# Two small matmuls on zeros for each tile of x in the opening of a decoder trunk on eight cores

## The chip, the cores and the metric

The kernel runs on one Trainium2 chip, on all 8 of its cores, in one launch. Every core does the same work on its own rows, without traffic to the others. The time is that of the slowest core on the device, in microseconds. Cores 0 to 3 are one die of the chip and cores 4 to 7 the other.

## What is computed

One step of a decoder layer: an RMS norm, an input projection that feeds four mixers (pooling, a Conformer convolution, a spatial gating unit, a short gated convolution), an output projection, a residual, a second norm and a squared-ReLU MLP. All in float32; the model width is 1024, the MLP width 4096, 2048 prompt rows and 8 x 4 sample rows.

```python
def decoder_layer(x, ...):
    h = rms_norm(x, g_mix_pre)
    z = h @ w_in
    y_a, nb_pool = pool_mixer(z[..., :gw], ...)
    y_b, nb_conv = conformer_conv(z[..., gw:3 * gw], ...)
    y_c, v_rows = chunk_spatial_gating(z[..., 3 * gw:5 * gw], ...)
    y_d, nb_short = short_gated_conv(z[..., 5 * gw:], ...)
    o = jnp.concatenate([y_a, y_b, y_c, y_d], axis=-1) @ w_out
    x = x + rms_norm(o, g_mix_post)
    f = rms_norm(x, g_ffn_pre)
    f = jnp.square(jax.nn.relu(f @ w_up)) @ w_down
    x = x + rms_norm(f, g_ffn_post)
    return x, nb_pool, nb_conv, nb_short, v_rows
```

## The kernel before

Each core has 256 prompt rows with 30 rows ahead of them for the convolutions, and 4 sample rows: 290 columns (`NX`), 260 of them its own (`NTK`). Activations lie with channels on the partitions, in 8 tiles of 128 channels (`K`). A weight matrix is cut into chunks of 128 output channels, each 8 tiles of 128x128. There are 16 chunks of the input projection, 8 of the output projection, 32 of the up and 32 of the down projection, in this order.

Most chunks are multiplied in three parts (`three`, lines 854 to 856): the weights and the activations are each split into a part that the fast fp32r format holds (`w_hi`, `xg_hi`) and a rest (`w_lo`, `xg_lo`), and hi x hi, hi x lo and lo x hi are added up in PSUM. ScalarE makes `w_hi`, and VectorE, or GpSimd for chunks 5 to 23, makes `w_lo`. The first four chunks (`NATIVE`) are not split: as soon as a tile of x has landed and VectorE has scaled it into `y`, TensorE multiplies it with their raw f32 weights (line 921). That is the raw stage: for each of 8 tiles `k`, four matmuls into four PSUM banks (two of `gate`, two of `p`), 32 in all. Each plain f32 matmul leaves two records in the trace.

TensorE's order is the order in which the code is written. Ahead of the raw stage it runs 13 warm-up matmuls on the constant tile `rms_ones` (line 903), while the first tiles of x are on their way. In the tiles 6 and 7, counted from zero, the sum of squares (line 887) and the spread of the root to all partitions (line 896, into `side[1]`) stand between the raw matmuls. Behind the raw stage come chunks 4 to 15 of the input projection, with the mixers' own small matmuls between them, the output projection with the norm of the convolution, the norm, the up and the down projection, and the last norm.

`v_sb` is a tile of 3 x 256 columns for the gating unit's normalisation. GpSimd zeroes its third part, `v_sb[:, NCH, :]`, at the start as the sixth of its setup steps, each of which raises `pool_init` by one; ScalarE writes into it far behind the raw stage.

Of the kernel before, what the change touches and what calls it, by code (L numbers as in the profile page):

```python
# [22 lines left out]
P = 128  # L23
# [11 lines left out]
NCH = NPR // P  # L35
# [23 lines left out]
NATIVE = 4  # L59
# [8 lines left out]
Y_STEPS = [slice(0, 2), slice(2, 4), slice(4, 6), slice(6, 7), slice(7, 8)]  # L68
NBLK = 3
STAT, VAR = 300, 320  # L70

FIRST_UP = 3

# [9 lines left out]
def build_program():  # L83
    nc = bass.Bass("TRN2", target_bir_lowering=False)
    PE, DVE, SC, GP = nc.tensor, nc.vector, nc.scalar, nc.gpsimd
# [23 lines left out]
    def sb(name, shape, dt=F32, to=es):  # L109
        return to.enter_context(nc.sbuf_tensor(name, shape, dt))  # L110

    def sem(name):
        return es.enter_context(nc.semaphore(name))
# [37 lines left out]
    v_sb, v_n = sb("v_sb", [P, NCH + 1, GW], to=p1), sb("v_n", [P, NCH + 1, GW], to=p1)  # L151
# [17 lines left out]
    side = [es.enter_context(nc.psum_tensor(f"side{i}", [P, 512], F32)) for i in range(2)]  # L169
# [7 lines left out]
    pool_init, sguw_causal = sem("pool_init"), sem("sguw_causal")  # L177
# [52 lines left out]
    def psum(name, i):  # L230
        return bank[OUT[name, i] % NBANK]
# [28 lines left out]
    def raw_chunk(c):  # L260
        return raw_pair(c // 2)[:, :, c % 2 * P:(c % 2 + 1) * P]
# [31 lines left out]
    with es, nc.Block() as block:  # L293
# [558 lines left out]
        def _(pe):  # L852
# [22 lines left out]
            def in_projection(c, name, t, n0):  # L875
                pe.wait_ge(*lo_turn(c))
                wait_bank(pe, name, t)
                weight_chunk(c, psum(name, t)[:, 0:NX - n0], xg_hi[:, :, n0:NX], xg_lo[:, :, n0:NX])

            def mean_square(squares, first, done=None):  # L880

                for b, (block, _) in enumerate(blocks(squares.shape[1])):
                    mm = PE.matmul(side[0][:, STAT + b:STAT + b + 1], squares[:, block], rms_ones[:, 0:1],  # L887
                                   start=first and b == 0, stop=done is not None and b == NBLK - 1)
                if done is not None:
                    mm.then_inc(done, 1)  # L890

            def spread(n, root_inv, done):

                pe.wait_ge(root_inv, 1)
                for b, (_, new) in enumerate(blocks(n)):
                    mm = PE.matmul(side[1][:, new], root[:, b:b + 1].broadcast_to([P, P]), ident[:, P - (new.stop - new.start):P],  # L896
                                   start=True, stop=True)
                mm.then_inc(done, 1)

            def keep_warm(n, to=side[0]):  # L900

                for _ in range(n):
                    PE.matmul(to[:, 0:P], rms_ones[:, :], rms_ones[:, :], start=True, stop=True)  # L903
# [2 lines left out]
            pe.wait_ge(pool_init, 2)  # L906
            keep_warm(WARM[0])

            for k in range(K):
                pe.wait_ge(xg_ready, k + 1)  # L910
                for c in range(NATIVE):
                    if k == 0 and c == T:
                        pe.wait_ge(second_in, 16)
                    if k == K - 2 and c == NATIVE - 1:
                        pe.wait_ge(x_sum, K - 1)
                        mean_square(sq_sum[:, :], True, x_ms)
                    if k == K - 1 and c == 1:
                        pe.wait_ge(pool_init, 8)
                        spread(NX, x_r, x_spread)
                    out = psum("gate", c) if c < T else psum("p", c - T)  # L920
                    last = PE.matmul(out[:, 0:NX], raw_chunk(c)[:, k, :], y[:, k, :], start=(k == 0), stop=(k == K - 1))  # L921
                    if k == K - 1:
                        last.then_inc(chunk_done, 1)
            for t in range(T):
                in_projection(4 + t, "v", t, HC)
            for t in range(T):
# [4 lines left out]
            for i in range(NCH + 1):  # L931
                n = P if i < NCH else NSM
                wait_bank(pe, "rows", i)
                for t in range(T):
                    last = PE.matmul(psum("rows", i)[0:n, t * P:(t + 1) * P], v_rows[:, t, i * P:i * P + n], centre[:, :],  # L935
                                     start=True, stop=True)
# [18 lines left out]
            for t in range(T):  # L955
                wait_bank(pe, "gating", t)
                out = psum("gating", t)
                for h in range(2):
                    a, hd = h * HEAD, 2 * t + h
                    w = slice(hd * HEAD, (hd + 1) * HEAD)  # L960
                    for i in range(NCH):
                        PE.matmul(out[a:a + HEAD, i * P:(i + 1) * P], v_n[:, i, w], sguw[:, hd, :], start=True, stop=True)  # L962
                    last = PE.matmul(out[a:a + HEAD, NPR:NTK], v_n[0:NSM, NCH, w], sguw[0:NSM, hd, 0:NSM],
                                     start=True, stop=True)
# [84 lines left out]
            for k in range(K):  # L1049
                pe.wait_ge(x1_hi, k + 1)  # L1050
                for i in range(FIRST_UP):
                    for w in (w_hi, w_lo):
                        PE.matmul(psum("up", i)[:, 0:NTK], w[:, (UP0 + i) % NSLOT, k, :], xg_hi[:, k, HC:NX],  # L1053
                                  start=k == 0 and w is w_hi, stop=False)
                pe.wait_ge(x1_lo, k + 1)
                for i in range(FIRST_UP):
                    last = PE.matmul(psum("up", i)[:, 0:NTK], w_hi[:, (UP0 + i) % NSLOT, k, :], xg_lo[:, k, HC:NX],
                                     start=False, stop=k == K - 1)
# [8 lines left out]
            for m in range(K):  # L1067
                wait_bank(pe, "f", m)
                for q in range(Q):
                    c = DN0 + Q * m + q  # L1070
# [93 lines left out]
```

## Time and profile before

| what | us |
|---|---|
| median of 3 runs | 319.24 (317.77 to 319.33) |
| the profiled execution | 319.71 |
| its span, core 6 (slowest) | 318.1 |
| TensorE matmul busy | 303.1 (95%) |
| VectorE busy | 172.0 (54%) |
| ScalarE busy | 149.2 (47%) |
| GpSimd busy | 75.8 (24%) |

The profile is of one execution; times in its rows are microseconds from the start of the span. PE is TensorE's matmuls, PEld its weight loads, DVE VectorE, ACT ScalarE, POOL GpSimd. PEclk and the clock by core are the granted TensorE clock as a share of full speed. Matmuls are pipelined: a record's own duration is longer than the step from one to the next, so steps are taken from stretches. Some matmul records can be missing.

### The profile page before, as it was taken

To read this page: it belongs to the slowest core of one execution; us is meant where nothing else is said; L and a number is where in the kernel's file an instruction comes from. 1 tells how busy PE (TensorE), PEld (TensorE's weight loads), DVE (VectorE), ACT (ScalarE), POOL (GpSimd) and SP (SyncE) were. 2 spreads that over 40 slices of the span, in tenths; PEclk is the share of its full clock that TensorE was granted. 3 is DMA by queue.
4 is the path that set the end of the run, shared out by engine and by line. 5 is a ranking of instruction groups with operands and counts; after the bars stand their busy time and mean duration, and the time that the engine had idled before them with its cause. 6 is when DMAs were issued, how large, how long until landed. Compare 5 with 4: busy or idle time off the path is not lost.

```text
span 318.1 us, 6427 instructions; the slowest of 8 cores (315.8 to 318.1 us)
## 1 busy us (share of the span) xinstructions
PE 303.1 (95%) x2274; PEld 295.9 (93%) x2274; DVE 172.0 (54%) x304; ACT 149.2 (47%) x260; POOL 75.8 (24%) x71
## 2 busy tenths in 40 slices
PE   8999999999999999999999999999999999999930
PEld 8779999999999999999999999999999999999930
DVE  1436887772449582896656667674443553430051
ACT  3448359524574343795555556463443344420010
POOL 2527967997956050000000000000000000000000
PEclk9888888888888688888888999999999999999985
DMA  6999950343556930699757666669759554000016
GB/s 163 276 335 284 338 177 5 130 132 134 170 121 114 306 100 2 150 261 261 190 148 167 169 185 182 182 185 227 216 133 234 163 149 117 2 2 0 2 35 99
DMA packets 31518, 49.68 MB, mean 156 GB/s; under 512 B 3576, under 2 KB 27648, under 8 KB 28800
## 3 DMA queue, kind: packets, MB, share of 16 engines
q1 hardware_dynamic: 31488, 49.28, 56.2%
q8 instruction: 19, 0.31, 0.4%
q14 instruction: 11, 0.09, 0.1%
HBM read 48.11 MB, written 1.17 MB: 155 GB/s over the span
## 4 chain that ended last, share of the span: by engine, by line
PE 92%; DVE 3%; issue 2%; DVEq 0%; POOL 0%; ACT 0%; ACTq 0%; POOLq 0%
PE bank L854 26%; PE bank L856 26%; PE bank L855 26%; PE bank L921 6%; PE side L903 2%; PE side L887 1%; PE side L896 1%; PE bank L962 1%; DVE xg_lo L781 1%; DVE xsq L843 1%; DVE first_sb L791 1%; DVE xsq L786 1%; PE bank L935 1%; PE bank L1053 1%; PE side L997 0%
## 5 line engine op out<-in xcount | busy, mean ns | idle before, releaser
L854 PE MATMUL bank<-xg_hi,w_hi 128*128 128x260 f32 (+2 forms) x328 | 98.4, 300 | 0.0
L856 PE MATMUL bank<-xg_hi,w_lo 128*128 128x260 f32 (+2 forms) x328 | 97.7, 298 | 0.0
L855 PE MATMUL bank<-xg_lo,w_hi 128*128 128x260 f32 (+2 forms) x328 | 97.5, 297 | 0.0
L856 PE MATMUL bank<-u_hi,w_lo 128*128 128x260 f32 x256 | 72.3, 283 | 0.0
L854 PE MATMUL bank<-u_hi,w_hi 128*128 128x260 f32 x256 | 72.3, 282 | 0.0
L855 PE MATMUL bank<-u_lo,w_hi 128*128 128x260 f32 x256 | 72.1, 282 | 0.0
L854 PEld LDWEIGHTS bank<-xg_hi,w_hi 128*128 128x128 f32 x328 | 68.3, 208 | 0.4 <-issue 0.3
L855 PEld LDWEIGHTS bank<-xg_lo,w_hi 128*128 128x128 f32 x328 | 68.4, 209 | 0.1
L856 PEld LDWEIGHTS bank<-xg_hi,w_lo 128*128 128x128 f32 x328 | 68.3, 208 | 0.0
L453 ACT ACTIVATE w_hi<-raw 128x1024 fp32r<-128x1024 f32 x40 | 41.9, 1052 | 20.1 <-PE bank L856 19.2
L453 ACT ACTIVATE w_hi<-first_sb 128x1024 fp32r<-128x1024 f32 x40 | 42.0, 1054 | 19.8 <-PE bank L856 19.8
L282 DVE TENSOR_TENSOR w_lo<-raw,w_hi 128x1024 fp32r<-128x1024 f32 x33 | 40.8, 1236 | 16.0 <-ACT w_hi L453 16.0
L282 DVE TENSOR_TENSOR w_lo<-first_sb,w_hi 128x1024 fp32r<-128x1024 f32 x32 | 39.4, 1232 | 16.4 <-ACT w_hi L453 16.3
L854 PEld LDWEIGHTS bank<-u_hi,w_hi 128*128 128x128 f32 x256 | 48.2, 188 | 0.0
L856 PEld LDWEIGHTS bank<-u_hi,w_lo 128*128 128x128 f32 x256 | 48.1, 188 | 0.0
L855 PEld LDWEIGHTS bank<-u_lo,w_hi 128*128 128x128 f32 x256 | 48.1, 188 | 0.0
L566 ACT ACTIVATE square_u<-relu_u 128x260 f32<-128x260 f32 x32 | 13.5, 422 | 32.8 <-DVE relu_u L824 32.1
L824 DVE SCALAR_TENSOR_TENSOR relu_u<-bank,r_bc 128x260 f32<-128x260 f32 x32 | 13.6, 427 | 25.1 <-PE bank L856 25.1
L603 DVE SCALAR_TENSOR_TENSOR side<-g_ext,first_sb,side 128x256 f32<-128x256 f32 x58 | 24.2, 482 | 0.2
L854 PE MATMUL bank<-y_hi,w_hi 128*128 128x260 f32 x64 | 19.8, 309 | 0.0
L856 PE MATMUL bank<-y_hi,w_lo 128*128 128x260 f32 x64 | 19.4, 302 | 0.0
L855 PE MATMUL bank<-y_lo,w_hi 128*128 128x260 f32 x64 | 19.3, 302 | 0.0
(155 smaller groups left out, 373.4 us busy)
## 6 DMA issues: line engine op xcount, KB each, us to landing
first_sb<-w SPq DMA_DIRECT2D x20, 1024.0 KB, 7.2
raw<-w SPq DMA_DIRECT2D x19, 1024.0 KB, 6.1
first_sb<-first SPq DMA_DIRECT2D x7, 401.0 KB, 8.5
raw_early<-w SPq DMA_DIRECT2D x2, 1024.0 KB, 12.0
raw<-w SPq DMA_DIRECT2D x2, 512.0 KB, 13.0
y<-xsq SPq DMA_DIRECT2D x3, 260.0 KB, 5.2
first_sb<-first SPq DMA_DIRECT2D x1, 328.0 KB, 3.2
y<-xsq SPq DMA_DIRECT2D x2, 130.0 KB, 6.2
```

The costliest lines, as they stand in the source:

```text
L282: return eng.tensor_tensor(w_lo[:, c % NSLOT, :, :], raw_chunk(c), w_hi[:, c % NSLOT, :, :].bitcast(F32), op=ALU.subtract)
L453: SC.activation(w_hi[:, c % NSLOT, :, :], raw_chunk(c), ACT.Copy).then_inc(hi_ready, 1)
L566: SC.activation(square_u[:, i % 2, :], relu_u[:, i % 2, :], ACT.Square).then_inc(u_squared, 1)
L603: DVE.scalar_tensor_tensor(out=out, in0=g_ext[:, t, k:k + NPR], scalar=col("conv_w", t * CONV_W + k), in1=side[t][:, 0:NPR], op0=ALU.mult, ...
L781: DVE.scalar_tensor_tensor(out=xg_lo[:, k, HC:NX], in0=x_sb[:, k, HC:NX], scalar=col("ffn_pre", k), in1=xg_hi[:, k, HC:NX].bitcast(F32), o ...
L786: DVE.tensor_tensor(xsq[:, a:e, 0:NTK], xsq[:, a:e, 0:NTK], over_tiles(side[1][:, 0:NTK], e - a), op=ALU.mult)\
L824: DVE.scalar_tensor_tensor(out=relu_u[:, i % 2, :], in0=psum("up", i)[:, 0:NTK], scalar=0.0, in1=r2_bc[:, 0:NTK], op0=ALU.max, op1=ALU.mul ...
L854: PE.matmul(out, a_hi, b_hi, start=first, stop=False)
L855: PE.matmul(out, a_hi, b_lo, start=False, stop=False)
L856: return PE.matmul(out, a_lo, b_hi, start=False, stop=last)
L903: PE.matmul(to[:, 0:P], rms_ones[:, :], rms_ones[:, :], start=True, stop=True)
L921: last = PE.matmul(out[:, 0:NX], raw_chunk(c)[:, k, :], y[:, k, :], start=(k == 0), stop=(k == K - 1))
```

## The change

Behind the second and behind the fourth raw matmul of each tile of x but the last, TensorE does a 128x128 matmul of one half of the zeroed part of `v_sb` with the other half, into the first 128 columns of `side[1]`, which nothing reads before the spread overwrites it. Ahead of the raw stage it waits until GpSimd has zeroed `v_sb`. These are 14 more matmuls, 28 more records; nothing else moves, and no other engine's instructions differ.

```diff
+REST_AFTER = (1, NATIVE - 1)
...
             pe.wait_ge(pool_init, 2)
             keep_warm(WARM[0])
 
+            pe.wait_ge(pool_init, 6)
             for k in range(K):
                 pe.wait_ge(xg_ready, k + 1)
                 for c in range(NATIVE):
...
                     last = PE.matmul(out[:, 0:NX], raw_chunk(c)[:, k, :], y[:, k, :], start=(k == 0), stop=(k == K - 1))
                     if k == K - 1:
                         last.then_inc(chunk_done, 1)
+                    elif c in REST_AFTER:
+                        PE.matmul(side[1][:, 0:P], v_sb[:, NCH, 0:P], v_sb[:, NCH, P:2 * P], start=True, stop=True)
```

## Rows read from the trace of the kernel before

**Rows 1.** The page: busy tenths and clock in 40 slices of 7.95 us.
```profile
PE   8999999999999999999999999999999999999930
...
PEclk9888888888888688888888999999999999999985
DMA  6999950343556930699757666669759554000016
```

**Rows 2.** The page: the chain that ended last, by engine and line.
```profile
PE 92%; DVE 3%; issue 2%; DVEq 0%; POOL 0%; ACT 0%; ACTq 0%; POOLq 0%
```

**Rows 3.** Span and mean granted clock by core: the shortest and the longest.
```profile
core 3: 315.8 us, clock 0.890
...
core 6: 318.1 us, clock 0.884
```

**Rows 4.** Granted clock by stretch: stretch, PE busy (records), PEclk, DMA share, GB/s.
```profile
core 0: us, PE busy (x), PEclk, DMA share, GB/s
...
11.60:12.00 0.40, 0.40 (x4) 0.96 0.91 313
...
core 2: us, PE busy (x), PEclk, DMA share, GB/s
...
14.00:15.00 1.00, 1.00 (x5) 0.93 0.89 288
...
174.10:174.30 0.20, 0.20 (x3) 0.82 0.05 15
174.30:174.50 0.20, 0.20 (x4) 1.00 0.00 0
...
core 6: us, PE busy (x), PEclk, DMA share, GB/s
11.00:11.40 0.40, 0.40 (x3) 1.00 0.90 297
11.40:11.60 0.20, 0.20 (x2) 0.89 0.94 321
11.60:12.00 0.40, 0.40 (x2) 0.81 1.04 337
...
106.00:110.00 4.00, 4.00 (x21) 0.55 0.97 321
174.10:174.30 0.20, 0.20 (x3) 0.98 0.92 261
...
176.00:300.00 124.00, 124.00 (x1036) 1.00 0.50 136
```

**Rows 5.** Timeline of PE, core 6: start, length, engine, line, operation, tiles.
```profile
1.44 5.75 PE L903 MATMUL side<-rms_ones 128*128 128x128 f32 x26 [1.44 <-POOL head_mean L346]
...
7.52 3.58 PE L921 MATMUL bank<-y_mix,first_sb 128*128 128x290 f32 x14
...
12.30 9.69 PE L921 MATMUL bank<-y_mix,first_sb 128*128 128x290 f32 x32
...
39.56 1.86 PE L935 MATMUL bank<-centre,v_rows 128*128 128x128 f32 x12
```

**Rows 6.** PE by stage on core 6, columns as in the fourth group.
```profile
7.03:26.70 19.67, 19.67 (x79) 0.85 0.99 301
26.40:75.00 48.60, 48.60 (x354) 0.81 0.53 168
75.00:103.30 28.30, 28.30 (x222) 0.81 0.54 134
...
109.50:120.00 10.50, 10.21 (x75) 0.81 0.42 124
120.00:174.10 54.10, 54.10 (x408) 0.81 0.66 169
...
126.00:174.00 48.00, 48.00 (x362) 0.81 0.74 190
```

**Rows 7.** Lines 624 and 352: durations (ns, min/median/max), first and last start.
```profile
L624 DVE TENSOR_SCALAR y_mix<-first_sb x8: 371/373/529, 4.3 to 16.5; 128x290 f32<-128x290 f32 x8
...
L352 POOL MEMSET v_sb<- x1: 317/317/317, 2.1 to 2.1; 128x256 f32 x1
```

**Rows 8.** The mixers' last inputs and their users, columns as before.
```profile
L603 DVE SCALAR_TENSOR_TENSOR conv<-g_ext,first_sb,side x2: 472/478/483, 72.2 to 73.1; 128x256 f32<-128x256 f32 x2
...
L989 PE MATMUL side<-conv,centre x4: 436/441/441, 75.1 to 75.9; 128*128 128x260 f32 x4
...
L394 POOL TENSOR_TENSOR pool_d<-pool_d,a_ext x1: 1257/1257/1257, 63.3 to 63.3; 128x550 f32<-128x550 f32 x1
...
L971 PE MATMUL bank<-pool_d,wpool_sb x4: 432/436/532, 68.7 to 69.7; 128*128 128x256 f32 x4
```

## The prediction

> **What bounds the kernel now.** I read the page first. PE is busy in nearly every slice, and the granted clock is not: it starts near full, stays at 0.8, with one slice of 0.6, from the second to the 22nd of 40, and is then back at full until the end nears [rows 1]. The chain that ended last is 92% PE [rows 2]. So the time is TensorE's stream times its clock, and both have to be read by stage. All cores have nearly the same span and mean clock [rows 3], so core 6, the slowest, stands for the chip.
>
> The second view is the granted clock in narrow stretches [rows 4]. On core 6 it is 1.00 until 11.4 us, 0.89 from 11.4 to 11.6 and 0.81 after: with 1.00 ahead and 0.81 behind, the fall is at about 11.48. It is 0.98 from 174.1 to 174.3 and 1.00 after, so the rise is at about 174.12. Full speed is 2.4 GHz, so 0.81 is a third level between the two that the array otherwise has. What did the engine do before each? Before the fall: 4.5 us of the raw stage, plain f32 matmuls without a gap, on all cores. On the other die core 0 falls between 11.6 and 12.0 us and core 2 only between 14 and 15 (0.93, so at about 14.6); both rise between 174.1 and 174.3. Before and after the rise PE does the same thing, the up projection in the fp32r split, and for the whole of 176 to 300 the clock is 1.00 on a stream without gaps. So the low level lasted 162.6 us on core 6 and some 159.7 on core 2, ended where nothing changed on TensorE, and the dense stream behind it did not bring it back.
>
> Third, the rates. A raw matmul leaves two records of 128x290. At full clock 14 records took 3.58 us with a last one of 0.41, so (3.58 - 0.41) / 13 = 0.244 us each; at 0.81, 32 records took 9.69 with a last one of 0.47, so 9.22 / 31 = 0.297 [rows 5]. That ratio is the ratio of the clocks: the raw stage is bound by the array alone. It isn't short of data: the last tile of x is scaled at 16.5 us [rows 7], while PE works on raw matmuls to 26.7 and is busy in all of the 19.67 us [rows 6]. The fp32r stream gains less from the clock: 362 matmuls in 126 to 174, two of them begun earlier, are 48.00 / 360 = 0.1333 us each; 1036 in 176 to 300 are 124.00 / 1034 = 0.1199 [rows 4, 6]. The full clock takes 10.06% off it, not 19%.
>
> **The change, part by part.** *The wait.* TensorE now waits for the sixth step of GpSimd's setup, the zeroing of `v_sb`, ahead of the raw stage. That memset starts at 2.1 us and takes 0.32 [rows 7]; the raw stage starts at 7.03. It costs nothing, and no other queue stands behind it.
>
> *The matmuls.* Seven of the eight tiles of x get two each, 14 matmuls, which leave 28 records of 128 columns. Nothing hides them, since PE has no idle time in the stage. Their price is bounded by two rows: the warm-up's 128-column f32 records took (5.75 - 0.29) / 25 = 0.218 us at half the clock, so 0.109 at full; those of L935 took (1.86 - 0.31) / 11 = 0.141 at 0.81, so 0.115 at full, with two changes of tile among them [rows 5]. I take 0.109 at full and 0.109 / 0.8125 = 0.134 at 0.81; 28 of them are 3.05 us or 3.75 us. If each took as long as a raw record they would be 6.8 us, the upper end; below 3.0 they can't go, since 128 columns were streamed no faster in any row.
>
> *What they do to the clock.* This is the term that decides, and no row shows it directly: no earlier stretch mixes zeros into the stream. The nearest rows on either side are the raw stage, in which the clock fell on both dies, and the fp32r stream of 176 to 300, in which it stayed on all cores [rows 4, 6]. What did the engine do in each? In the first a record took 0.244 us, 585 cycles of 2.4 GHz, or twice its 290 columns: random data in every cycle. In the second a matmul took 0.1199 us, 288 cycles for 260 columns: nearly as dense, with random weights in the up projection as well. The changed raw stage has, for each tile, 8 records of random data (1.95 us) and 4 of zeros (0.44 us). Its random part is thus as dense as before within a record, and thinner than both over a tile. I take the side of the fp32r row, to which the tile as a whole is nearer: the clock stays. The delays also speak for it: the fall came 4.5 us behind the start of the stage on core 6 and 7.6 on core 2, which is not how a stream looks that is far beyond what is borne. Against it: the opening has the DMA queues full as well (0.9 or more of the engines in the second to fifth slice, 8 to 40 us, [rows 1]), which the later stretch has not. If the clock does not stay, the whole gain below is gone; that is the first rival.
>
> *The sum if the clock stays.* Raw stage: 64 x 0.244 = 15.6; the mean square, the spread and their changes are what is left of the 19.67 us over 18 records at 0.244 and 46 at 0.297, 1.6; zeros 3.05; together 20.25, or +0.6. In-projection and mixers to 75.0: 48.6 x 0.1006 = -4.9. Output projection to 103.3: 28.3 x 0.1006 = -2.8. First up chunks, which wait for the residual's pieces from VectorE: between 0 and 10.5 x 0.1006 = 1.06, I take -0.5. Up projection to 174.1: 54.1 x 0.1006 = -5.4 [rows 6]. The norms between are chains of latencies and stay. Sum -13.0. Against the profiled execution, 319.71 us (span 318.1 and 1.6 around it), that is 306.7; the median of the runs, 319.24, gives 306.2. **I forecast 306.2.**
>
> *What is late next.* In the mixers the last filter tap ends at 73.1 + 0.48 = 73.6 and TensorE's centring of it starts at 75.1; `pooled` is ready at 64.6 and used at 68.7 [rows 8]. That slack, 1.5 and 4.1 us, is less than the 4.9 us that PE would gain there, but VectorE waits for PE on the way too, and would get its inputs earlier. If none of the 4.9 came through, the sum is -8.1, or 311. At the other end, the short f32 matmuls of the mixers gaining the full 19% and the first up chunks their 1.06 give some -15, or 304; I set 303 as the low end of this case.
>
> **The rivals.** *The clock falls all the same, in the raw stage.* For it: most of the stage is as it was; all cores still stream random data from 7 us on, with full queues beside it. Then 8 zero records run at full clock and 20 at 0.81: 0.87 + 2.68 = +3.55. The low level lasts as long as before, so 3.55 us of the up projection move behind the rise and gain 10.06%, -0.36. Net +3.2: **322.4**. This is the case on the slow side; it decides if the clock still falls on one die, since the slowest core sets the time.
>
> The trace shows the clock fall on all cores soon after the raw stage starts, and rise again at 174.1 under load [rows 4, 6]. The Trainium skill, "TensorE: Matmul & The Clock Gate", section "Seeing it yourself", tells of a peak-current limit that takes a die to 13/16 once three of its cores run dense matmuls, holds it while the load lasts, and is not tripped by operands that are all zero. By that rule eight cores that still run dense random data lose the clock as before, and the time is this rival's 322.4. The level agrees with the trace (0.81); that it holds while the load lasts does not, as the load lasted past 174.1 and the clock was 1.00.
>
> *The clock falls later, behind the raw stage.* The in-projection was never run at full clock beside full DMA queues. Falling at 30 us, the low level would end at 192.6: +0.6 for the raw stage, -0.3 for 27 to 30, and 18.5 us more of the up projection at the low level, +1.9; **321.4**. Falling at 100 it is +1.3, 320.5. Moving the low stretch changes little, as it covers the same kind of work.
>
> **How the numbers follow.** Clock stays: 0.55. Falls in the raw stage: 0.27. Falls later: 0.13, a few hundredths of it within 0.5% (1.6 us, about what a measurement of this kernel can tell from no change). Something in between, such as a fall late in the run: 0.05. So faster 0.55, same 0.08, slower 0.37. The likeliest case alone has 303 to 311; as the other side holds over a third, the range reaches to 324, with a dearer zero record allowed for, and from 302.
>
> **What would show it.** Right: granted clock 1.00 from 8 us to the end of the matmuls on all cores but for the dip behind the norm, where some cores show 0.55 in 106 to 110 us now [rows 4]; raw stage about 20.2 us; fp32r matmuls 0.120 us in the in-projection; zero records 0.109 us. Wrong by the first rival: 0.81 before 27 us, and a rise some 162 us behind the fall. If the clock stays and the time is above 311, VectorE or GpSimd ends the waits of the mixers; if the low level is gone on one die alone, the other die's cores set the time.

## The result, and the profile after

The changed kernel took 322.72 us in the median of 6 executions (322.27 to 323.22), the kernel before 319.28 (317.77 to 329.20). The ratio is 1.0126, 95% interval 1.010 to 1.0153: slower by 1.3%, where 306.2 was forecast. The interval leaves out two executions of each kernel that count as slow: 322.27 and 322.66 of the changed one, whose times are like the others, and 324.36 and 329.20 of the kernel before. In four of the six executions of the changed kernel some cores are much shorter than the slowest.

The spans by core show where the forecast held. Span and mean granted clock of the changed kernel's cores in the profiled execution (322.27 us):

```profile
core 2: 304.9 us, clock 0.973
core 3: 305.5 us, clock 0.978
core 4: 320.4 us, clock 0.877
...
core 6: 320.7 us, clock 0.883
```

Cores 2 and 3 took the span that the forecast asks of all eight (306.7 less 1.6 around it, 305.1). The other three pairs did not. Where they lost it, the clock by stretch shows; columns as in the fourth group of rows, the changed kernel, cores 0, 2 and 6:

```profile
core 0: us, PE busy (x), PEclk, DMA share, GB/s
...
95.00:102.00 7.00, 5.03 (x41) 1.00 0.73 183
102.00:108.00 6.00, 5.74 (x42) 1.00 0.95 334
108.00:109.00 1.00, 1.00 (x10) 0.83 1.76 295
...
core 2: us, PE busy (x), PEclk, DMA share, GB/s
...
20.00:95.00 75.00, 75.00 (x609) 1.00 0.60 177
95.00:102.00 7.00, 5.77 (x32) 0.68 0.92 236
...
108.00:109.00 1.00, 1.00 (x11) 1.00 1.00 315
...
110.00:270.00 160.00, 159.77 (x1328) 1.00 0.52 165
...
core 6: us, PE busy (x), PEclk, DMA share, GB/s
...
11.00:12.00 1.00, 1.00 (x7) 1.00 0.93 305
12.00:20.00 8.00, 8.00 (x42) 1.00 1.00 302
20.00:95.00 75.00, 75.00 (x608) 1.00 0.65 176
95.00:102.00 7.00, 5.79 (x37) 0.76 0.79 177
102.00:108.00 6.00, 5.76 (x43) 1.00 0.97 297
108.00:109.00 1.00, 1.00 (x10) 0.93 0.93 307
...
110.00:270.00 160.00, 159.73 (x1198) 0.81 0.56 167
270.00:271.00 1.00, 1.00 (x9) 0.84 0.08 16
271.00:272.00 1.00, 1.00 (x11) 1.00 0.00 0
```

The raw stage, the in-projection and the output projection ran at full clock on all cores: the fall of [rows 4] at 11.5 us is gone. On core 6 it has moved. TensorE idles and waits in the norm (95 to 102, half clock in part), goes back to dense work, and at 108.63 the clock falls to 0.81 (0.93 in that microsecond). It rises at 270.85. That is 162.2 us, as long as before. On core 2 there is the same pause, and no fall. Core 0 falls in the same microsecond as core 6 without any half clock: it is idle for 2 us between 95 and 102 and is at 1.00 up to 108.

Three rows of the timeline of the changed kernel on core 6 show the price of the zeros (line 924 is the raw matmul, 928 the zeros):

```profile
6.57 1.14 PE L924 MATMUL bank<-y_mix,first_sb 128*128 128x290 f32 x4
7.55 0.38 PE L928 MATMUL side<-v_sb 128*128 128x128 f32 x2
7.77 1.14 PE L924 MATMUL bank<-y_mix,first_sb 128*128 128x290 f32 x4
```

Two records take the 0.22 us from 7.55 to 7.77, four raw records the 0.98 from 6.57 to 7.55: 0.11 and 0.245 each, the full clock's rates.

The stages, by the start of the first instruction of each on the timeline, in us:

| stage | before, core 6 | after, core 6 | after, core 2 | forecast |
|---|---|---|---|---|
| raw stage | 19.4 | 19.9 | 19.9 | +0.6 |
| in-projection and mixers | 48.6 | 43.7 | 43.7 | -4.9 |
| output projection, to the sum of squares | 28.3 | 26.6 | 26.6 | -2.8 |
| norm | 6.2 | 5.6 | 6.3 | 0 |
| first up chunks | 10.5 | 10.8 | 10.1 | -0.5 |
| up and down | 182.4 | 192.7 | 177.3 | -5.4 |

Core 2 went by the forecast in every row but the output projection, which gained 1.7 of 2.8. Core 6 was 7 us ahead at the first up chunks and lost 10.3 behind them. The low level covered everything from the raw stage to 54 us into the up projection in the kernel before. Now its first 4.6 us lie on the first up chunks and the rest on the dense stream of up and down: from 113.2 to 270.9, 157.7 us, 104 more than before. At the 10.06% of the prediction that is 10.4 us, as much as the loss.

The wait that ends last in the output projection is a new one, in the waits of TensorE of the changed kernel on core 6:

```profile
PE side L889 <- POOL sq_sum L435: 1.2, 1, 1.2
```

TensorE is 1.2 us early for the sum of squares. GpSimd, which TensorE's clock does not speed up, has no idle time left there: its last weight split ends at 85.2, and its six additions of squares, of about 1.5 us each, run to 96.6. The chain that ended last shows it, with 11% on GpSimd where [rows 2] have none, 6% in the weight splits (`w_lo`) and 3% in the sum of squares:

```profile
PE 78%; POOL 11%; issue 5%; DVE 3%; ACT 0%; DVEq 0%; POOLq 0%; ACTq 0%
PE bank L856 22%; PE bank L858 22%; PE bank L857 22%; POOL w_lo L284 6%; PE bank L924 5%; POOL sq_sum L435 3%; PE side L905 2%; PE side L889 1%; PE side L898 1%; PE side L928 1%; DVE xg_lo L783 1%; DVE xsq L845 1%; POOL y_lo L371 1%; DVE first_sb L793 1%; DVE xsq L788 1%
```

### The profile page after: what moved, and what is told of

Read it like the earlier page. It is cut to its first block, busy times and chain, and to the rows that moved or that the text cites. A ratio compares the mean times of both kernels' runs of the same rounds, so it can differ in the third digit from the quotient of the medians.

```text
span 320.7 us, 6484 instructions; the slowest of 8 cores (304.9 to 320.7 us)
## 1 busy us (share of the span) xinstructions
PE 305.0 (95%) x2302; PEld 298.4 (93%) x2302; DVE 174.4 (54%) x304; ACT 149.2 (47%) x260; POOL 78.0 (24%) x71
## 4 chain that ended last, share of the span: by engine, by line
PE 78%; POOL 11%; issue 5%; DVE 3%; ACT 0%; DVEq 0%; POOLq 0%; ACTq 0%
PE bank L856 22%; PE bank L858 22%; PE bank L857 22%; POOL w_lo L284 6%; PE bank L924 5%; POOL sq_sum L435 3%; PE side L905 2%; PE side L889 1%; PE side L898 1%; PE side L928 1%; DVE xg_lo L783 1%; DVE xsq L845 1%; POOL y_lo L371 1%; DVE first_sb L793 1%; DVE xsq L788 1%
## 5 line engine op out<-in xcount | busy, mean ns | idle before, releaser
L856 PE MATMUL bank<-u_hi,w_hi 128*128 128x260 f32 x256 | 75.5, 295 | 0.0
L858 PE MATMUL bank<-u_hi,w_lo 128*128 128x260 f32 x256 | 75.5, 295 | 0.0
L857 PE MATMUL bank<-u_lo,w_hi 128*128 128x260 f32 x256 | 75.4, 295 | 0.0
L856 PEld LDWEIGHTS bank<-u_hi,w_hi 128*128 128x128 f32 x256 | 52.7, 206 | 0.0
L858 PEld LDWEIGHTS bank<-u_hi,w_lo 128*128 128x128 f32 x256 | 52.7, 206 | 0.0
L857 PEld LDWEIGHTS bank<-u_lo,w_hi 128*128 128x128 f32 x256 | 52.7, 206 | 0.0
L924 PE MATMUL bank<-y_mix,first_sb 128*128 128x290 f32 x64 | 18.6, 411 | 0.0
L284 POOL TENSOR_TENSOR w_lo<-first_sb,w_hi 128x1024 fp32r<-128x1024 f32 x8 | 17.5, 2207 | 4.1 <-ACT w_hi L455 3.9
L284 POOL TENSOR_TENSOR w_lo<-raw,w_hi 128x1024 fp32r<-128x1024 f32 x7 | 16.7, 2404 | 7.2 <-ACT w_hi L455 7.2
```

The costliest lines, as they stand in the source:

```text
L284: return eng.tensor_tensor(w_lo[:, c % NSLOT, :, :], raw_chunk(c), w_hi[:, c % NSLOT, :, :].bitcast(F32), op=ALU.subtract)
L856: PE.matmul(out, a_hi, b_hi, start=first, stop=False)
L857: PE.matmul(out, a_hi, b_lo, start=False, stop=False)
L858: return PE.matmul(out, a_lo, b_hi, start=False, stop=last)
```

## The experiments

The runs came on several chips, and the kernel before does not take the same time on them. A pair of cores (0 and 1, 2 and 3, and so on) falls together in every execution here, which the mean clock by core shows: under 0.95 with a fall, over 0.95 without, and about 0.88 for a single fall. So each run is counted in pairs, over all its executions, beside the kernel before on the same chip. The numbers of the chips are only names. The mean clock tells that a pair fell; where it fell is known for the profiled executions alone.

| kernel | chip | median us | pairs with a fall | before there: median, pairs |
|---|---|---|---|---|
| changed | first | 322.72 | 18 of 24 | 319.28, 4 of 4 in the profile |
| one zero per tile | 6 | 320.79 | 48 of 48 | 318.65, 49 of 52 |
| random data for zeros | 6 | 321.74 | 16 of 16 | the same |
| zeros in the first up chunks too | 6 | 324.88 | 13 of 24 | the same |
| before, pause on constants | 6 | 325.41 | 22 of 24 | the same |
| before, idle pause | 7 | 314.64 | 1 of 16 | 305.57, 4 of 52 |
| changed, norm's pause filled | 7 | 307.42 | 0 of 16 | the same |
| zeros in four tiles | 7 | 306.86 | 1 of 40 | the same |
| changed | 5 | 307.21 | 0 of 20 | 310.71, 9 of 48 |
| zeros in four tiles | 5 | 305.46 | 0 of 24 | the same |
| filled pause | 5 | 306.31 | 0 of 24 | the same |
| filled pause, zeros in first up chunks | 5 | 308.12 | 0 of 24 | the same |
| filled pause | 8 | 322.56 | 5 of 20 | 318.49, 33 of 36 |
| filled pause, zeros in four tiles | 8 | 320.79 | 3 of 20 | the same |
| before, idle pause | 8 | 338.85 | 28 of 28 | the same |
| filled pause, four zeros in each of four tiles | 11 | 307.89 | 0 of 24 | 318.33, 9 of 56 |
| changed | 11 | 308.33 | 2 of 28 | the same |
| filled pause, zeros in four tiles | 11 | 306.17 | 0 of 32 | the same |

### Is it the zeros, and how many?

```diff
-PE.matmul(side[1][:, 0:P], v_sb[:, NCH, 0:P], v_sb[:, NCH, P:2 * P], start=True, stop=True)
+PE.matmul(side[1][:, 0:P], raw_chunk(c)[:, k, :], y[:, k, 0:P], start=True, stop=True)
```

> The changed kernel with random data in place of the zeros: the added 128-column matmuls multiply the raw weights of that chunk with the first 128 columns of y, into the same unread columns of side[1]. Theory A, the zeros keep the clock because they draw less: the clock falls in the raw stage as before the change, rise some 162.6 us later, time as in the first rival of the prediction, 322.4. Theory B, it is the shorter matmuls or the breaks between records that keep it: no fall in the raw stage, a later one behind the norm, time like the changed kernel, 322.7. The clock by stretch tells them apart, not the time.

```diff
-REST_AFTER = (1, NATIVE - 1)
+REST_AFTER = (NATIVE - 1,)
```

> The changed kernel with one zero matmul for each of the seven tiles, behind the fourth raw matmul, in place of two. If half of the zeros is enough to keep the clock in the raw stage, the fall moves to about 107 us as in the changed kernel, and the time is 322.7 less 7 x 0.218 = 1.5: 321.2. If it is not enough, the clock falls in the raw stage on most pairs of cores, the rise comes 162.6 us later, and the time is that of before plus 7 x 0.25 less 0.2: 320.8. The times are close; the clock by core tells them apart (0.81 before 27 us or not).

With random data all eight cores of the profiled execution fell in the raw stage, as theory A asks, and 321.74 lies by its 322.4. Granted clock on core 0 with the random data:

```profile
core 0: us, PE busy (x), PEclk, DMA share, GB/s
8.00:11.00 3.00, 3.00 (x17) 1.00 0.94 275
11.00:13.00 2.00, 2.00 (x11) 0.86 0.95 313
13.00:15.00 2.00, 2.00 (x11) 0.81 0.95 247
```

With one zero per tile three pairs of the profiled execution fell there (core 2 stands for them), and one pair, 0 and 1, kept the clock and fell behind the norm:

```profile
core 0: us, PE busy (x), PEclk, DMA share, GB/s
...
13.00:15.00 2.00, 2.00 (x11) 1.00 0.98 296
15.00:95.00 80.00, 79.17 (x626) 1.00 0.71 187
...
106.00:110.00 4.00, 3.67 (x26) 0.82 0.80 260
...
core 2: us, PE busy (x), PEclk, DMA share, GB/s
...
11.00:13.00 2.00, 2.00 (x10) 0.90 0.99 316
13.00:15.00 2.00, 2.00 (x9) 0.81 0.98 298
```

Three of the twelve executions with one zero took 330 us; in each of them one pair has a mean of 0.825, lower than one fall gives.

The changed kernel itself did not run on chip 6. The next experiment did, with the same raw stage: 11 of its 24 pairs kept the clock to the end, where none of the 16 pairs with random data did. So the same instructions with other operands give the other clock: it is the data, not the breaks or the shorter shape. The zeros make the fall in the raw stage rarer and don't rule it out: in the profiled execution of that next experiment one pair of four lost the clock there all the same, between 13 and 15 us.

The Trainium skill, "TensorE: Matmul & The Clock Gate", section "Seeing it yourself", says that the limit is driven by current and that operands that are all zero don't trip it. That the data decides agrees with these runs; none of them measures a current. The Trainium skill says there that the whole die goes down; here pairs of one die went apart, cores 2 and 3 at 304.9 us beside 0 and 1 at 320.

### Why does it fall behind the norm?

First, zeros at the restart as well, two behind each tile of the first up chunks, from a zeroed tile of their own:

```diff
                 for i in range(FIRST_UP):
                     for w in (w_hi, w_lo):
                         ...
+                PE.matmul(side[0][:, 0:P], zeros[:, :], zeros[:, :], start=True, stop=True)
                 pe.wait_ge(x1_lo, k + 1)
                 ...
+                PE.matmul(side[0][:, 0:P], zeros[:, :], zeros[:, :], start=True, stop=True)
```

> The changed kernel with 16 more zero matmuls in the stage that restarts TensorE behind the norm (first up chunks), two for each tile. Theory A, the second fall at about 108.4 us comes from TensorE going back to dense random data after its pause, as the first one did in the raw stage: the zeros soften the restart as they did there, no core falls, granted clock 1.00 from 8 us to the end but for the norm's dip, span like that of the two undisturbed cores of the changed kernel (304.9) plus 16 x 0.218 = 3.5 us at most, some of it hidden in the waits for VectorE: 305 to 308. Theory B, the limit is a matter of the cores' total draw in that stage (weights prefetched, all engines busy) and the zeros are too few: falls as before near 108, 323 to 326.

One execution of six had no fall at all, 310.52 us (theory A has 305 to 308), the others 324 to 326: theory A's clock in one, theory B's time in five. In the profiled one two pairs still fell near 109, one in the raw stage, one not at all. Not decided by this run.

Then a pause where the kernel before has none: ahead of up chunk 26, behind the rise of the clock, once with TensorE on the constant tile, once idle until seven chained GpSimd operations are done.

```diff
             for i in range(FIRST_UP, FF):
+                if i == 26:
+                    keep_warm(30)                # the first of the two
+                    pe.wait_ge(idle, 7)          # the other
                 pe.wait_ge(*lo_turn(UP0 + i))
```

> The kernel before with a pause in the up projection at about 190 us, behind the rise of the clock: 30 matmuls on the constant tile (6.5 us) ahead of chunk 26, with no idle time. Theory A, it is the return from little draw to dense random data at full clock that makes the clock fall: some pairs of cores fall 4 to 8 us behind the pause, the low level then lasts to the end of the matmuls, some 105 us x 0.1006 / 0.8994 = +11.7, time 319.3 + 6.5 + 11.7 = 337.5. Theory B, the restart behind the norm falls for another reason (idle time, full DMA queues, all engines at once): no second fall, time 319.3 + 6.5 = 325.8.

> The kernel before with an idle pause in the up projection, behind the rise of the clock: TensorE waits ahead of chunk 26 for seven chained GpSimd multiplications of 128x290 that start when chunk 25 is done (7 x 0.86 = 6 us, 7 with the waits). Theory A2, it takes real idle time and the return from it: some pairs fall 4 to 8 us behind the pause and stay low to the end of the matmuls, 319.3 + 7 + 11 = 337. Theory B, what made the clock fall behind the norm is not the pause: no second fall, 319.3 + 7 to 9 (half clock behind the idle time) = 327.

> The kernel before with the idle pause of some 6 to 7 us in the up projection, once more, for a chip on which it takes 319 without it. Theory A2, a return from idle makes the clock fall anywhere: several pairs fall a second time behind the pause, 335 to 340. Theory B, only the places where all engines and the DMA queues start together do: no second fall, 319 + 7 to 9 = 327. On a chip where cores rarely fall it gave 314.6 and no fall behind the pause.

With the pause on constants four of six executions took 325.1 to 325.6, its 6.5 us and nothing else, and one 327.37. In the sixth, 336.11, one pair of the 24 has a mean of 0.834. The kernel before on that chip has 2 such pairs of 52, in an execution of 334.12, so this is theory B. The idle pause on chip 7 told nothing, since hardly a core falls there. On chip 8 it gave 338.85, theory A2: in six of seven executions pairs fell a second time, 9 of 28 pairs with a mean clock of 0.82, while none of the 36 pairs of the kernel before there is under 0.876. The one execution without a second fall took 328.65. The granted clock shows the fall on core 4, and core 2 beside it, where the same pause led to no fall (TensorE idle from 193 to 199 on core 4, by its records):

```profile
core 2: us, PE busy (x), PEclk, DMA share, GB/s
...
176.00:188.00 12.00, 12.00 (x101) 1.00 0.48 168
...
196.00:204.00 8.00, 4.74 (x26) 0.57 0.09 27
...
212.00:300.00 88.00, 88.00 (x737) 1.00 0.41 132
...
core 4: us, PE busy (x), PEclk, DMA share, GB/s
...
176.00:188.00 12.00, 12.00 (x101) 1.00 0.49 167
...
196.00:204.00 8.00, 4.57 (x22) 0.57 0.14 45
204.00:209.00 5.00, 5.00 (x44) 1.00 0.24 72
209.00:212.00 3.00, 3.00 (x25) 0.82 0.54 229
212.00:300.00 88.00, 88.00 (x662) 0.81 0.40 132
```

The order is that of the norm on core 6: idle, half clock, full clock on dense data, fall. Here the DMA share behind the pause is 0.24 and none of the norm's work is near, so full queues and the first up chunks' own work aren't needed for it. The pause is neither needed nor enough, though: on chip 6 second falls, by the mean clock, came without one (2 of 52 pairs of the kernel before, 3 of 48 with one zero), and in the profiled executions of the changed kernel on chips 5 and 11 all cores pause in the norm, most with the half clock, and none falls. The two pauses ran on different chips (6 and 8), on both of which nearly every pair falls in the kernel before.

The counter-test is to take the pause away: TensorE multiplies the ready weights of up chunk 0 with each other through the norm. `fill(n, ...)` is n such matmuls of 128x256, `keep_warm` is matmuls on the constant tile.

```diff
...
+            fill(11, side[1])
             pe.wait_ge(o_sum, K - 2)
             mean_square(sq_sum[:, 0:NTK], True)
             pe.wait_ge(o_squared, K)
             mean_square(y[:, K - 1, 0:NTK], False, o_ms)
-            keep_warm(WARM[1], side[1])
+            fill(7, side[1])
             spread(NTK, o_r, o_spread)
-            keep_warm(WARM[2])
+            fill(16, side[0])
```

> The changed kernel with TensorE kept on dense random data through the norm's pause: 11 + 7 + 16 matmuls of 128x256 in fp32r on the ready weights of up chunk 0 (0.115 us each, 3.9 us in all), in the idle time ahead of the sum of squares and in place of the 2 + 6 warm-up matmuls on the constant tile. Theory A, it is the return from little draw to dense random data that makes the clock fall: with no pause there is no fall near 108 us, no half clock at 98 either, all pairs at 1.00 from 8 us on in most executions: 303 to 307. Theory B, what makes it fall lies in the first up chunks themselves (all engines and the DMA queues at once): falls near 106 as before, 322 to 323.

> The changed kernel with TensorE kept on random data through the norm's pause (as in the run with the filled pause). On a chip where the kernel before takes 319: theory A, the return from the pause makes the clock fall, no fall near 108 us, 303 to 308 in most executions; theory B, the first up chunks do it by themselves, 322 to 323 with falls near 106. On a chip where no core falls: 307.5.

> The changed kernel with the norm's pause filled with random matmuls, once more, for a chip on which the kernel before takes 319. Theory A, the return from the pause makes the clock fall: 303 to 308 with no fall near 108 us on most pairs of cores. Theory B, the first up chunks do it by themselves: 322 to 323, falls near 106. On a chip where cores rarely fall: 306 to 307.5, and nothing is told.

On chips 7 and 5 no core fell, with times of 307.42 and 306.31 that tell the cost alone. On chip 8, 5 of 20 pairs fell, where the changed kernel had 18 of 24 on the first chip. In the profiled execution there (306.44 us) none did; core 4 through the norm and beyond:

```profile
core 4: us, PE busy (x), PEclk, DMA share, GB/s
8.00:95.00 87.00, 87.00 (x669) 1.00 0.67 196
95.00:102.00 7.00, 7.00 (x59) 1.00 0.92 262
102.00:110.00 8.00, 7.19 (x53) 1.00 0.85 260
110.00:290.00 180.00, 179.99 (x1499) 1.00 0.46 147
```

TensorE is busy through 95 to 102, and the half clock that most cores of the changed kernel have there is gone on all eight. That speaks for theory A, but does not show it: changed and filled kernel never met on a chip of this kind, and no trace shows where the five pairs fell. With four of five executions holding a fall, the median (322.56) is no better.

### How long are the zeros needed, and the fastest version

```diff
-elif c in REST_AFTER:
+elif c in REST_AFTER and k < K // 2:
```

> The changed kernel with the zeros in the first four tiles of x alone (8 matmuls in place of 14). Theory A, the return to dense data is what counts and the zeros only soften it: four tiles (7 to 16.5 us) outlast the 4.5 to 7.6 us after which the clock fell before, the raw stage keeps its clock, the fall comes near 107 us on most pairs; 322.7 less 6 x 0.218 = 321.4. Theory C, the raw stream itself is too heavy for as long as it lasts: the clock falls some 5 us behind the last zeros, near 21 us, and rises near 183; about the same time, 321.0. The clock by stretch tells them apart.

> The changed kernel with zeros in the first four tiles of x alone. On a chip where the kernel before takes 319: theory A, the zeros soften the return to dense data, raw stage keeps its clock, falls near 107 us, 321.4; theory C, the raw stream is too heavy for as long as it lasts, falls near 21 us, 321.0, told apart by the clock by stretch. On a chip where no core falls: 305.5 + 8 x 0.218 = 307.2.

> Filled pause, and zeros in the first four tiles of x alone (8 matmuls). On a chip where the kernel before takes 319: if the raw stage needs zeros only at its start and the fill keeps the clock behind the norm, 302 to 306, faster than both kernels. If the raw stream is too heavy for as long as it lasts, falls near 21 us and 320 to 321. On a chip where cores rarely fall: 1.3 less than with all 14 zeros, 305.

> Filled pause with zeros in the first four tiles alone, beside the changed kernel on one chip. Theory A, the return from low draw to dense random data makes the clock fall: far fewer pairs fall than in the changed kernel, a part of the executions with none, 305 to 306, the others 320 to 322. Theory B: as many fall as in the changed kernel. On a chip where cores rarely fall: 304 to 306.

> The changed kernel itself, beside the next three on one chip, since the kernel before took 305.6 on the chip of the last runs, where no core fell, and 319 on the others. If this chip falls in the raw stage (before near 319): 322.7, with the falls behind the norm. If it doesn't (before near 305.5): the price of the 14 zero matmuls alone, 305.5 + 3.1 = 308.6.

> The changed kernel, beside the filled ones on one chip. On a chip where the kernel before takes 319: most executions have two or three pairs of cores at 0.88, 322.7. On a chip where cores rarely fall: 307.2 to 308.6, no pair falls.

> The changed kernel with the pause of the norm filled with random matmuls and with 16 zero matmuls in the first up chunks. On a chip where the kernel before takes 319: if either the return from the pause or the draw of the first up chunks makes the clock fall, this takes away both, and most executions stay at 1.00 on all cores: 305 to 309, faster than both kernels. If it falls there all the same, 323 to 325, and the cause is neither. On a chip where no core falls: 305.5 + 3.1 + 1 to 3 = 310 to 312.

> Filled pause, and zeros behind every raw matmul of the first four tiles (16 in all, none in the later tiles). If the falls left with the filled pause lie in the raw stage and denser zeros at its start keep them away, all cores stay at 1.00 in nearly every execution: 305.5 + 8 x 0.218 = 307.2. If they lie elsewhere, some executions still have a pair of cores at 0.88 and 322.

No difference in falls shows between zeros in four tiles and in seven: with the filled pause 3 of 20 pairs fell on chip 8 against 5 of 20, and in its profiled execution no core fell near 21 us or anywhere, which is theory A's case (core 6 has the half clock in the norm there, 0.84 from 95 to 102, and no fall behind it); on chips 5, 7 and 11 together 1 of 96 fell with zeros in four tiles, where the kernel before had 22 of 156. They cost less: on chip 5 the changed kernel is 1.0097 times the executions of the kernel before without a fall (1.0082 to 1.0111), the four tiles alone 1.0041 (1.0027 to 1.0055). The other two kernels of that last group, more zeros with the filled pause, only cost more (308.12 and 307.89).

Filled pause and four tiles together gain by having fewer executions with a fall. On chip 11 none of eight has one, 306.17 in the median (305.89 to 306.40), against 8 of 14 for the kernel before, 318.33 (304.13 to 321.40, mean 313.2), and 2 of 7 for the changed one, 308.33. On chip 8 two executions have none (305.41 and 305.67) and three have one pair down (320.8 to 321.8): the mean is 315.0 against 318.7 for the kernel before, the median, 320.79, is above its 318.49, and the changed kernel did not run there. Where nothing falls they cost 0.3% (1.0032, 1.0018 to 1.0046).

## Why the prediction was wrong

**The raw stage: right.** PE was bound by the array (19.9 us for 20.25 forecast, counted to the next stage), the zeros cost 0.109 us a record, the wait cost nothing, and the clock stayed on all cores of the profiled execution. That it is the zeros' data was argued and is shown by the run with random data; that they do not hold it on every pair, chip 6 shows.

**The sum if the clock stays: right in the main, where it stayed.** Core 2's span is 304.9 for 305.1. The mixers gained 4.9 of 4.9 though their slack was less; the output projection gained 1.1 less, since GpSimd's sum of squares became late, which the prediction did not price. Its stages gained 11.5 of the 13.0; that the span agrees to 0.2 is luck, as the raw stage began 0.5 earlier and the end behind the last down chunk took about 1 less, neither of them forecast.

**The step that failed:** "I take the side of the fp32r row, to which the tile as a whole is nearer: the clock stays", taken for the whole kernel from the raw stage and the stream of 176 to 300. The norm was passed over with "chains of latencies and stay". Behind it TensorE goes from idle to dense work at full clock, which no row of the kernel before had shown at that clock, because the low level lay over it. There the clock fell on six of the eight cores, near 108 us, for 162 us. [Rows 4] held the hint: 0.55 in 106 to 110 us is the half clock behind such a pause. Why it falls there is supported by the idle pause on chip 8 and not shown for the norm itself.

**The rival that came true** was the fall behind the raw stage, given 0.13. Its price was too small, +1.3 for a fall at 100 and +3.4 measured. Its way of counting takes 10.06% off all that the kernel before did between 27 us and the fall, norm and waits included. For a fall at 108.6 that is 90.8 us and a gain of 9.1, 8.5 with the zeros' 0.6, and core 6 was 7 ahead. Behind, it adds 9.7 for the time from 174.1 to 270.9, and 10.3 were lost. The full clock had been spent where it is worth less, and the low level moved to where it is worth most. "Moving the low stretch changes little" was the wrong term.

**What the prediction could not have known** is that the answer depends on the chip: in all five executions on chip 5 and five of seven on chip 11 the changed kernel holds the clock and takes 307 to 308. Its mean is lower than that of the kernel before on chip 5 (307.2 to 311.2); on chip 11 the two can't be told apart (312.2 to 313.2).

**Open:** why the chips differ, where the falls lie that are left with the filled pause, and why a pair now and then falls a second time without a pause added. Two pairs of one execution of the filled kernel have means of 0.85 and 0.94, which a single fall at 12 or 108 us does not give.

## What to carry to other kernels

Read the granted clock by stretch and by core before pricing TensorE's work: here 162 us of low clock cost some 16 us (10.06% of them), where the longest wait of TensorE is 1.4, and operands of zeros in the right place took it out of the opening on 7 of the 8 pairs of two profiled executions. A low level that is lifted in one place uncovers every later place that it had covered; look through the rest of the program for returns from a pause to dense work, and ask what the level will then lie upon. Since such a gain depends on the chip, count cores and executions on several, not only the slowest core's median.

## What the runs showed of the hardware that was not expected

The low level lasts about as long wherever it begins: 162.6 us on core 6 before, 162.2 behind the norm. The two cores of a pair fall together, and apart from the other pair of their die. The same kernel before has a fall in 49 of 52 pairs on one chip and in 4 of 52 on another, 318.65 against 305.57 us. And an idle pause of 7 us in the middle of the up projection cost 20 us in the median (338.85 against 318.49), half of it by second falls, as the one execution without them took 328.65; one spent multiplying constants, on another chip, mostly cost only its own length.
